# Three token tiles that share their high by high products, at the start of a two-layer decoder kernel

### What does this kernel compute?

```python
def rms_norm(x, g):
    xf = x.astype(jnp.float32)
    y = xf * lax.rsqrt(jnp.mean(xf * xf, axis=-1, keepdims=True) + NORM_EPS)
    return (y * g.astype(jnp.float32)).astype(x.dtype)
...
def forward(x, pos, ret_mix, attn_mix, g_mix, w_in, w_br_ret, w_br_att, w_out, g_ffn, w_gu, w_down, g_final):
    ...
    for l in range(DEPTH):
        h = rms_norm(x, g_mix[l])
        proj = jnp.einsum('bld,de->ble', h, w_in[l])
        rq, rk, rv, rg, mq, mk, mv, gate_r, gate_a = split_proj(proj)
        ...
```

### Which lines change?

At the start of the program TensorE runs 16 transposes of the identity as soon as it has landed, and 18 more after the transpose of the norm's weights. The input's eight transposed tiles go through the banks from 0 on, one copy moves each, and all eight copies come before the first low part; WL of the first unit comes after all eight low parts. ScalarE writes the first WH after six high parts, and squares the rows behind all of them. In each layer the first three tiles are made together: their high by high products first, then low by high, then high by low; the square sums follow in the midst of the third round. Tiles 4 and 5 go to banks 5 and 7. CL is loaded after the first tile is done, and the sample columns are multiplied by the norm's weights ahead of the variance.

```diff
     def first_bank(f):
-        return (0, 2, 1, 3)[f % 4]
+        return {4: 5, 5: 7}.get(f, (0, 2, 1, 3)[f % 4])
...
-            hold(sp, tile_done, lay * NT + 1)
-            sp.dma_start(CL[:], consts_layer).then_inc(cl_in, 16)
             hold(sp, x_lo, lay * NX + KT)
             sp.dma_start(XTD.ap()[:, :, SEQ:N], XN).then_inc(xs_kept, 16)
+            hold(sp, tile_done, lay * NT + T0["mqk"] + 1)
+            sp.dma_start(CL[:], consts_layer).then_inc(cl_in, 16)
...
         pe.wait_ge(consts_in, 16)
+        for i in range(16):
+            pe.transpose(PS[:, 1, 0:P], IDENT, IDENT)
         pe.wait_ge(stk_ready, 1)
         pe.wait_ge(g_in, 48)
         pe.transpose(PS[:, 0, 0:40], GIN[:], IDENT[0:40, 0:40]).then_inc(xt_done, 1)
+        for i in range(18):
+            pe.transpose(PS[:, 1, 0:P], IDENT, IDENT)
         for m in range(KT):
...
-            if m == 2:
+            if m == 0:
                 pe.wait_ge(g_ready, 1)
...
-                bank = (4 + 2 * m + (t == TT - 1)) % 8
+                bank = (2 * m + (t == TT - 1)) % 8
...
+            def first_tiles():
...
+                pe.wait_ge(hi_ready, lay * NU + 1)
+                pe.wait_ge(tile_free, lay * NT + T0["mqk"] + 2)
+                for k in kk:
+                    if k in (0, 6, 7):
+                        pe.wait_ge(hi_val, lay * NX + max(6, k + 1))
+                    for t in range(3):
+                        pe.matmul(out(t), rows_at(XH, k, t), wh[:, k], start=k == 0, stop=False)
+                for t in range(3):
+                    for k in kk:
+                        if t == 0:
+                            pe.wait_ge(x_lo, lay * NX + k + 1)
+                        pe.matmul(out(t), rows_at(XL, k, t), wh[:, k], start=False, stop=False)
+                split_ready(U0["mqk"])
+                for t in range(3):
+                    if t == 2:
+                        square_sums(2 * lay + 1)
+                    for k in kk:
+                        last = pe.matmul(out(t), rows_at(XH, k, t), wl[:, k], start=False, stop=k == KT - 1)
+                    last.then_inc(tile_done, 1)
...
-                pe.wait_ge(tile_free, lay * NT + T0["mqk"] + (max(2, f - 1) if f else 1))
+                pe.wait_ge(tile_free, lay * NT + T0["mqk"] + (f - 1 if f > 5 else 2))
...
-            for f in range(6 * TT):
+            first_tiles()
+            for f in range(3, 6 * TT):
                 first_tile(f)
-                if f == 0:
-                    square_sums(2 * lay + 1)
...
             hi_x = act.activation(XH[:, m, :], XT[:, m, :], ACT.Copy, scale=GT[:, m:m + 1])
             hi_x.then_inc(hi_val, 1)
-            if m >= 3:
...
-                act.activation(XSQ[0:n, m - 3, :], XIN[0:n, m - 3, :], ACT.Square, accum_out=SUM0[0:n, m - 3:m - 2])\
-                    .then_inc(sq_ready, 1)
-            if m == 4:
+            if m == 5:
                 act.wait_ge(landed[0], 32)
                 act.activation(WH[:, 0, :], RAW[:, 0, :], ACT.Copy).then_inc(hi_ready, 1)
...
+        for t, n in enumerate(ROWS):
+            act.activation(XSQ[0:n, t, :], XIN[0:n, t, :], ACT.Square, accum_out=SUM0[0:n, t:t + 1]).then_inc(sq_ready, 1)
...
         def input_tile(m):
             dve.wait_ge(xt_done, m + 2)
-            dve.tensor_copy(XT[:, m, 0:SEQ], PS[:, (4 + 2 * m) % 8, :])
-            dve.tensor_copy(XT[:, m, SEQ:N], PS[:, (5 + 2 * m) % 8, 0:NS]).then_inc(xt_copied, 1)
-        input_tile(0)
+            b = 2 * m % 8
+            dve.tensor_copy(XT[:, m, :], PS[:, b:b + 2, :].rearrange("p a c -> p (a c)")[:, 0:N]).then_inc(xt_copied, 1)
         for m in range(KT):
-            if m + 1 < KT:
-                input_tile(m + 1)
+            input_tile(m)
+        for m in range(KT):
             dve.wait_ge(hi_val, m + 1)
             dve.scalar_tensor_tensor(out=XL[:, m, :], in0=XT[:, m, :], scalar=GT[:, m:m + 1],
...
-            if m == 5:
-                dve.wait_ge(hi_ready, 1)
-                dve.tensor_tensor(WL[:, 0, :], RAW[:, 0, :], WH[:, 0, :].bitcast(F32), ALU.subtract).then_inc(lo_ready, 1)
+        dve.wait_ge(hi_ready, 1)
+        dve.tensor_tensor(WL[:, 0, :], RAW[:, 0, :], WH[:, 0, :].bitcast(F32), ALU.subtract).then_inc(lo_ready, 1)
```

More of the change, by code:

```diff
@@ L669, in sample_part, with rows_at, out @@
                 return last
+            def first_tiles():
+                wh = WH[:, 0, :].rearrange("p (k c) -> p k c", c=UC)
+                wl = WL[:, 0, :].rearrange("p (k c) -> p k c", c=UC)
+                def rows_at(x, k, t):
+                    return x[:, k, t * P:(t + 1) * P]
+                def out(t):
+                    return PS[:, first_bank(t), 0:UC]
+                pe.wait_ge(hi_ready, lay * NU + 1)
[17 more added lines that the diff above has]
+                    last.then_inc(tile_done, 1)
             def first_tile(f):
@@ L684, in first_tile @@
                 for k in kk:
-                    if f == 0 and k in (0, 6, 7):
-                        pe.wait_ge(x_lo, lay * NX + KT - {0: 2, 6: 1, 7: 0}[k])
                     a, b = XH[:, k, t * P:t * P + n], XL[:, k, t * P:t * P + n]
@@ L1197, in _ @@
         act.dma_start(XIN[0:NS, TT - 1, :], x_sample.rearrange("b l d -> (b l) d")).then_inc(xs_in, 16)
-        act.wait_ge(dve_own, 1)
-        act.activation(XSQ[NS:2 * NS, TT - 1, 0:1], SUM0[NS:2 * NS, 0:1], ACT.Copy)
+        act.wait_ge(lo_ready, 2)
+        act.activation(XSQ[NS:2 * NS, TT - 1, 0:1], SM[NS:2 * NS, 90:91], ACT.Copy)
         act.wait_ge(g_ready, 1)
@@ L1204, in _ @@
             hi_x.then_inc(hi_val, 1)
-            if m >= 3:
[L1206 to L1209, removed]
-                act.activation(XSQ[0:n, m - 3, :], XIN[0:n, m - 3, :], ACT.Square, accum_out=SUM0[0:n, m - 3:m - 2])\
-                    .then_inc(sq_ready, 1)
-            if m == 4:
+            if m == 5:
                 act.wait_ge(landed[0], 32)
                 act.activation(WH[:, 0, :], RAW[:, 0, :], ACT.Copy).then_inc(hi_ready, 1)
+        for h in range(3):
+            act.wait_ge(x_in[h], 16)
+        act.wait_ge(xs_in, 16)
+        for t, n in enumerate(ROWS):
+            act.activation(XSQ[0:n, t, :], XIN[0:n, t, :], ACT.Square, accum_out=SUM0[0:n, t:t + 1]).then_inc(sq_ready, 1)
         with act.Fori(0, DEPTH) as lay:
@@ L1735, in retnet_pairs @@
                 return v[:, :, :, 0], v[:, :, :, 1]
+            dve.wait_ge(xs_kept, lay * 16 + 16)
+            dve.tensor_tensor(XN, XN, GT[:, bass.ds(lay * KT, KT)].unsqueeze(2).to_broadcast([P, KT, NS]),
+                              ALU.mult).then_inc(xn_ready, 1)
             variance(2 * lay + 1)
@@ L1739, in _ @@
             dve.tensor_scalar(RTK, RT, R_DK ** -0.5, None, ALU.mult).then_inc(rt_ready, 1)
-            dve.wait_ge(xs_kept, lay * 16 + 16)
-            dve.tensor_tensor(XN, XN, GT[:, bass.ds(lay * KT, KT)].unsqueeze(2).to_broadcast([P, KT, NS]),
-                              ALU.mult).then_inc(xn_ready, 1)
             for u in range(4):
```

### What did one profiled run look like?

The page is one execution under the profiler, slowest core; times in us unless marked ns, Lnnn a source line. Parts: engine busy times, 40 slices in busy tenths (PEclk is TensorE's granted clock), DMA queues, the critical chain, the costliest instruction groups (busy, mean ns, idle before and its releaser), DMA issues.

```text
span 2017.7 us, 45443 instructions
## 1 busy us (share of the span) xinstructions
PE 1982.9 (98%) x17009; PEld 1859.6 (92%) x17009; DVE 1127.0 (56%) x1804; ACT 802.7 (40%) x1276; POOL 130.5 (6%) x215
## 2 busy tenths in 40 slices
PE   7999999999999999999999899999999999999999
PEld 6968978998999999999988698789899999999999
DVE  6564423347445888953364643133664568998433
ACT  4366523322224355532233654233332334556222
POOL 0001120011000000000000012200110000000000
PEclk9999999999999999999999999999999999999999
DMA  5316784245334223342343177822543342332432
GB/s 199 127 45 205 216 272 126 84 139 170 122 106 130 84 83 104 104 131 86 99 155 129 58 219 219 285 70 94 168 142 111 105 139 63 105 101 83 142 86 94
DMA packets 259584, 262.36 MB, mean 130 GB/s; under 512 B 13354, under 2 KB 224466, under 8 KB 258642
## 3 DMA queue, kind: packets, MB, share of 16 engines
q1 hardware_dynamic: 241074, 190.69, 30.7%
q0 software_dynamic: 18208, 69.22, 10.7%
q10 hardware_dynamic: 128, 0.15, 0.0%
HBM read 234.98 MB, written 25.03 MB: 129 GB/s over the span
## 4 chain that ended last, share of the span: by engine, by line
PE 96%; ACT 1%; DVE 1%; issue 1%; DMA 1%; ACTq 0%; POOLq 0%; DVEq 0%; POOL 0%
PE PS L728 47%; PE PS L1123 17%; PE PS L708 3%; PE PS L884 3%; PE PS L709 3%; PE PS L710 3%; PE PS L688 2%; PE PS L689 2%; PE PS L690 2%; PE PS L895 2%; PE PS L942 1%; PE PS L667 1%; PE PS L824 1%; PE PS L840 1%; ACT PT L1303 1%
## 5 line engine op out<-in xcount | busy, mean ns | idle before, releaser
L1698 DVE TENSOR_TENSOR WL<-RAW,WH 128x2048 fp32r<-128x2048 f32 (+2 forms) x112 | 236.0, 2107 | 193.0 <-ACT WH L1222 192.9
L1222 ACT ACTIVATE WH<-RAW 128x2048 fp32r<-128x2048 f32 (+2 forms) x120 | 212.3, 1769 | 94.3 <-PE PS L728 86.6
L728 PE MATMUL PS<-XH,WH 128*128 128x272 f32 x1152 | 243.1, 292 | 0.0
L728 PE MATMUL PS<-XL,WH 128*128 128x272 f32 x1152 | 237.9, 288 | 0.0
L728 PE MATMUL PS<-XH,WL 128*128 128x272 f32 x1152 | 237.7, 288 | 0.0
L728 PEld LDWEIGHTS PS<-XH,WH 128*128 128x128 f32 x1152 | 180.7, 188 | 7.0 <-DVE EA L1990 4.6
L728 PEld LDWEIGHTS PS<-XL,WH 128*128 128x128 f32 x1152 | 181.0, 188 | 0.0
L728 PEld LDWEIGHTS PS<-XH,WL 128*128 128x128 f32 x1152 | 180.2, 189 | 0.0
L708 PE MATMUL PS<-WH,XH 128*128 128x256 f32 x512 | 152.1, 297 | 0.0
L709 PE MATMUL PS<-WL,XH 128*128 128x256 f32 x512 | 144.4, 282 | 0.0
L710 PE MATMUL PS<-WH,XL 128*128 128x256 f32 x512 | 143.8, 281 | 0.0
(11 more groups left out here) (384 smaller groups left out, 4677.5 us busy)
## 6 DMA issues: line engine op xcount, KB each, us to landing
RAW<-in_w_in SPq DMA_DIRECT2D x106, 512.0 KB, 4.6
RAW<-in_w_gu SPq DMA_DIRECT2D x128, 256.0 KB, 3.7
PG<-in_cache_k SPq DMA_DIRECT2D x64, 256.0 KB, 3.5
PG<-in_cache_k POOLq DMA_DIRECT2D x64, 256.0 KB, 3.4
RAW<-in_w_gu SPq DMA_DIRECT2D x24, 512.0 KB, 4.5
RAW<-in_w_down SPq DMA_DIRECT2D x32, 384.0 KB, 3.6
PG<-in_cache_v SPq DMA_DIRECT2D x44, 256.0 KB, 3.5
PG<-in_cache_v POOLq DMA_DIRECT2D x44, 256.0 KB, 4.1
```

The costliest lines, as they stand in the source:

```text
L728: last = pe.matmul(PS[:, 2 * pair + h, 0:HALF], w[:, i, c0:c0 + P], block[:, h * HALF:(h + 1) * HALF], start=first and i == 0 and a == 0, ...
L1222: act.activation(WH[:, slot, 0:n], RAW[:, slot, 0:n], ACT.Copy).then_inc(hi_ready, 1)
L1698: dve.tensor_tensor(WL[:, slot, 0:n], RAW[:, slot, 0:n], WH[:, slot, 0:n].bitcast(F32), ALU.subtract).then_inc(lo_ready, 1)
```

### What were the times without the change?

| what | value |
|---|---|
| time, median of 3 runs | 2019.01 us (2018.58 to 2020.07) |
| the profiled execution | 2019.35 us, its span 2017.7 us |
| TensorE products busy | 1982.9 us, 98% of the span |
| chain that ended last | PE 96%, ACT 1%, DVE 1%, issue 1%, DMA 1% |
| TensorE waited for the first layer's first WL | 5.1 us, once |
| TensorE busy between 18 and 23 us | 0.06 us |
| DMA share between 7.6 and 18 us, then 18 to 23 us | 1.04 to 1.10, then 0.05 |
| the second layer's first tile: first product, square sums behind it | 1014.22 us, 1017.17 us |

### Faster or slower?

The kernel needs nearly the same time, 0.23% less.

The change makes the kernel faster: 2014.77 us, median of 12 runs (2013.46 to 2017.70), against 2018.95 us, median of 12 runs of the kernel before (2017.64 to 2024.93). The ratio is 0.9977 with a 95% interval of 0.9969 to 0.9985, that is 3.0 to 6.3 us of some 2019.

A forecast was written before the change was run, and what follows sets the result against it. The prediction took TensorE to bound the kernel. With slow dummies the third tile ends at 34.0 us, 0.8 us earlier, the banks perhaps giving half a microsecond more, the second layer nothing: 2017.8 us, range 2012.0 to 2020.0.

The forecast's parts named there:

- only idle or slow TensorE time can be won: Whole kernel: the chain of waits gives TensorE 96% of the span; most winnable time lies at the first layer's start.
- the split of the weights leaves the wait: First layer's start: high by high products need only the high halves, so they no longer wait for the 2.29 us split.
- the third round of products: First layer's first three tiles: it starts when VectorE's copies, low parts and split end, at 30.1 us with slow dummies.
- a tile of 24 products as 2.85 us: First layer before the change: at some 2.85 us a tile, the third tile ends near 34.75 us.
- I expect the dummies to run slow too: Program start: the 34 dummy transposes take about 0.22 us each, so the input transposes start at 11 instead of 7.7.
- the sum: First layer's start with slow dummies: transposes end at 21.3, split at 30.1, third tile at 34.0, 0.8 us earlier.
- the strong way to faster: First layer's start: dummies raise the pace, input transposes take about 0.65 us a group, third tile near 28; 2012.5 us.
- the later loading of the constants is off the path: Loading the constants later was held to lie off the path; no time was given to it.
- For the second layer the prediction gave nothing: Second layer's start: TensorE's 2.15 us gap before its first product follows issue, not the split, so no gain.
- the two more banks: The two additional banks may give half a microsecond more, beyond the 0.8 us at the first layer's start.
- the likeliest case: Whole kernel: with the dummies slow, a predicted time of 2017.8 us.
- the prediction's two main cases: Whole time: faster by over 0.2%, chance 0.34; within 0.2%, chance 0.61. Slower had 0.05.

### Why the prediction's time held and several of its steps did not

The main cause of the measured outcome is the product order: the high by high products of three tiles run while VectorE makes the low parts, so TensorE no longer stands idle for the weights' low half at the start of the first layer. With the change complete the fourth token tile of the first layer, that of the samples, starts at 29.60 us instead of 34.94. With the product order alone put into the kernel before, it starts at 32.54 and the kernel takes 0.9986 of the time; with everything else of the change but the old order, it starts at 35.58 and the kernel is slower than before (1.0014). With everything of the change but the dummies, the early transposes of the identity, the kernel takes 0.9979 of the time, which is not told apart from the change's 0.9977.

Right: the prediction said that TensorE bounds the kernel, that only idle or slow TensorE time can be won, most of it at the start of the first layer, and that the split of the weights leaves the wait. The trace after shows the split ending at 24.67, 1.8 us later than before, with no wait for it.

Off: it also said that the third round of products, high by low, starts when VectorE's chain of copies, low parts and split ends. The round starts at 25.52, 0.85 us behind that, since the 24 high products ran at the lower of the two paces, 4.62 us, after TensorE had stood 2.07 us; from 18.21 on TensorE itself sets the time. The prediction also read a tile of 24 products as 2.85 us; its rows (1014.22 to 1017.17) give 2.95, and by that the third tile of the kernel before ends at 34.95, where the trace has 34.94.

Wrong, the step that set the number: "I expect the dummies to run slow too". The prediction took the input transposes of the kernel before, which stayed at 421 ns through ten microseconds, for proof that transposes do not raise TensorE's pace, and summed the third tile's end to 34.0 us. In the change the first 16 dummies take 3.67 us and the next 18 take 3.10, and behind them the input transposes run at 273 ns, 6.09 us for all 40. The fourth tile came at 29.60, so the 0.8 us that the sum gave to the start measured 5.3; the branch called the strong way to faster, in which the dummies do raise the pace, is nearer, with its third tile at 28. That branch took 0.65 us for a group of five quick transposes; it measured 0.76. What the kernel before showed was true of its own grouping only: with dummies in that grouping (four of 128 columns, then one of 32 rows) every transpose stayed slow to 22.85 us, the third tile ended at 36.30 instead of the 34.0 of the sum, and the kernel was no faster than before (1.0008). The Trainium skill, "TensorE: Matmul & The Clock Gate", Part 4: PE-mode transpose, states that the fast clock does not engage for transpose mode. The run with grouped dummies agrees with that, and the change does not: nothing but transposes had run on TensorE when they became quick. The measurement decides. The prediction took its rows to agree with that sentence, though one of them has later transposes of the kernel before at 273 ns.

The dummies alone are no gain: put into the kernel before, they left the wait for the low half (8.31 us) and cost 7 us in all. With the new order they bring the fourth tile forward by 2.7 us, from 32.32 to 29.60; in the whole time that is not resolved (2015.58 us without them, 2014.77 with them).

Wrong, and hidden by the result: "the later loading of the constants is off the path". With the constants loaded early again the change takes 2018.42 us, 0.9992 of the kernel before, and the interval (0.9983 to 1.0002) no longer excludes that nothing was won. The second layer pays: TensorE stands 3.48 us amid its first products, the granted clock falls behind that to 0.55, and the stretch to the fourth tile takes 16.75 us instead of 12.55. The late load by itself gains nothing (1.0000 when put into the kernel before), for there the gap does not open. It opens in every kernel that holds the dummies (3.05 us when the dummies alone were added, 1.0 us with late constants and the old product order) and in none of the four without them. The prediction looked for the late load only in the first layer, where it does lie off the path.

That the load of the constants delays something there is shown; that it delays TensorE's instructions is argued. The profile names no semaphore for the gap. In all ten traces one packet of 0.02 MB moves on an instruction queue (q8) soon after the second layer's first product: 0.4 to 0.6 us after it in the five kernels that load the constants late, 2.5 to 3.6 us after it in the five that load them early, with dummies or without. Where TensorE has the gap, it goes on 2.2 to 3.0 us after that packet. ScalarE, too, stands at that place for nothing the profile names, 4.2 to 5.1 us with early constants and 1.9 to 2.0 with late ones. The Trainium skill, "Runtime: NRT & Kernel Launch", Instruction fetch mechanics, states that an engine's instructions come in blocks of 16 KiB through a DMA queue of its own, and that a taken branch can force such a fetch. The rows fit this: the second layer begins with a branch back, the 109 packets of that queue hold 1.79 MB, about 16 KB each, and the dummies move all later instructions along, so that TensorE could run out of instructions amid its first products. No run moved the instructions by something other than the dummies.

For the second layer the prediction gave nothing, and the change lost 0.46 us there (12.09 to 12.55); with the product order alone, where no gap opens, that stretch took 11.73. For the two more banks it gave half a microsecond; with four banks the tile behind the samples' waited 0.98 us in the first layer and 0.36 us in the second. So the two layers' starts give 5.34 less 0.46, 4.9 us, against 4.2 us between the medians.

The range of 2012.0 to 2020.0 holds the 2014.77 because the quick dummies had been counted in at its low end; the likeliest case, 2017.8, was 3 us too slow. The change is 0.23% faster, just beyond the 0.2% that divided the prediction's two main cases, and so in the case given 0.34 and not in the one given 0.61. That the time held owes something to luck: with the dummies slow, as the likeliest case had them, nothing was won (1.0008), and that the constants must keep off the second layer's start was no part of the forecast.

### What carries over to other kernels?

When an operand comes in two parts, start with the products that need only the part which is ready first, over several tiles: the second part's making then costs nothing, even when it takes longer than before. Before you read from one row that a form of work leaves the pace low, look at how that work is spaced and grouped, and leave the other case more room. A large load that is off the path in the first pass of a loop can lie over the start of the next one; look there for gaps for which the profile names no releaser before you call its place free.

### What did the runs show of the hardware that was not expected?

- 34 back-to-back transposes of 128 by 128, begun at 3.26 us, made the transposes behind them quick (273 ns) by 10 us; 75 transposes in groups of four of 128 columns and one of 32 rows, from 3.22 to 22.85 us, did not (10.36 us for the last 40, as in the kernel before). Which trait of the grouping matters was not tried. The moment of the rise differs from trace to trace: of the 34, the last 18 took 3.10 us in the change and 2.20 us, at a median of 273 ns, when only the constants were put back to the early place.
- While TensorE's transposes took 421 ns, the granted clock of that stretch still reads 1.00: at the start of a program the durations tell the pace, not that column.
- A stand of 2.07 us at the start of the first layer, and one of 3.48 us amid the second layer's first products, were each followed by a granted clock of 0.50 (20 to 22 us) and 0.55 (1014 to 1016 us); 0.50 is the lower of the two levels, 1.2 of 2.4 GHz. So a short gap can cost more than itself: 2.73 us more of gap (3.48 against 0.75) made the stretch 4.2 us longer. The length of the stand alone does not decide it: ahead of the second layer's first product, 2.15 us in the kernel before left the clock at 1.00 (1014 to 1016 us), while 1.83 us in the change without dummies was followed by 0.50 (1016 to 1018 us).
- The attention stages show such a fall in five of the ten traces, four in the first layer and one in the second; in the two kernels compared each moved the lead by about 1.5 us. Runs of one kernel spread by 4 us (2013.46 to 2017.70 for the change).
- A load of 1188.5 KB, issued at the turn to the second layer, put off the packet of the instruction queue there from 0.4 to 0.6 us behind the first product to 2.5 to 3.6 us, and drew ScalarE's stand out from some 2.0 us to 4.2 to 5.1, in five traces against five.
